# Squares of a residual stream folded on GpSimd before a TensorE column sum

### What does this kernel compute?

```python
def rms_norm(x, g):
    x32 = x.astype(jnp.float32)
    y = x32 * lax.rsqrt(jnp.mean(x32 * x32, axis=-1, keepdims=True) + EPS)
    return (y * g.astype(jnp.float32)).astype(x.dtype)

for i in range(DEPTH):
    u = rms_norm(h, g_mix_pre[i])
    y = ...  # stick-breaking attention in layer 0, dilated attention in layer 1
    h = h + rms_norm(y, g_mix_post[i])
    u = rms_norm(h, g_ffn_pre[i])
    f = jnp.square(jax.nn.relu(u @ w_ff_in[i])) @ w_ff_out[i]
    h = h + rms_norm(f, g_ffn_post[i])
    gate = jax.nn.sigmoid(rms_norm(h, g_ple[i]) @ w_ple_gate[i])
    h = h + (p[i] @ w_ple[i]) * gate
```

### What does the change do?

GpSimd copies the squares of g = 0 into `lnv` and adds those of g = 1, 2 and 3 to it. TensorE no longer sums after each g; behind the first group of columns it waits for the last add and sums `lnv` with two matmuls. ScalarE, before it overwrites a buffer of squares, waits for GpSimd's reading of it instead of TensorE's. The entry to the second block is unchanged.

```diff
+            def folded_sums(i):
+
+                pe.wait_ge(*at("pool_folded", (i, 3)))
+                for j in range(2):
+                    last = mm(ps[:, 4, 0:S], ones, lnv[:, j * S:(j + 1) * S], j == 0, j == 1)
+                last.then_inc(*up("stat_summed", (i, 3)))
...
-                                if g == 0 and "sums" in p and j == 1 and kk in (3, 5):
-                                    square_sums(p["sums"], kk // 2 - 1)
...
                         if g == 0 and "sums" in p:
-                            square_sums(p["sums"], 2)
-                            square_sums(p["sums"], 3)
+                            folded_sums(p["sums"])
...
+        @block.gpsimd
+        def _(pool):
...
+            for p in phases:
+                if p["kind"] not in ("join", "scale"):
+                    continue
+                i = p["i"]
+                for g in range(4):
+                    pool.wait_ge(*at("stat_squares", (i, g)))
+                    if g == 0:
+                        nc.gpsimd.tensor_copy(lnv[:, :], sq[:, 0, :]).then_inc(*up("pool_folded", (i, g)))
+                    else:
+                        pool.wait_ge(*own())
+                        nc.gpsimd.tensor_tensor(lnv[:, :], lnv[:, :], sq[:, g % 2, :], ALU.add).then_inc(*up("pool_folded", (i, g)))
...
             def residual_squares(i, g):
 
                 if g >= 2:
-                    act.wait_ge(*at("stat_summed", (i, g - 2)))
+                    act.wait_ge(*(at("stat_summed", (i, g - 2)) if i == entry_i else at("pool_folded", (i, g - 2))))
                 act.wait_ge(*own())
                 nc.scalar.activation(sq[:, g % 2, :].rearrange("p (t c) -> p t c", t=2), h[:, 2 * g:2 * g + 2, 0:S], ACT.Square).then_inc(
                     *up("stat_squares", (i, g)))
```

More of the change, by code:

```diff
@@ L138 @@
  normed moved rotated swapped scores weights_exp weights_normed turned turned_copied attended
- ple_done max_ready fail_ready fail_summed stick_weights masked mod_taken mod_added mod_rows mod_turned mod_kept gated_silu tiles_ready squares_folded half_moved""".split()
+ ple_done max_ready fail_ready fail_summed stick_weights masked mod_taken mod_added mod_rows mod_turned mod_kept gated_silu tiles_ready squares_folded half_moved pool_step pool_folded""".split()
 def build(nc, A, out, noted, dry_stop=None):
@@ L1167, in _, with up, own @@
                 C.end("tensor", i)
+        @block.gpsimd
+        def _(pool):
+            def up(family, key=None):
+                return C.sems[family], C.raised("pool", family, key)
+            def own():
+                return C.sems[C.last["pool"][0]], C.last["pool"][1]
+            for p in phases:
[9 more added lines that the diff above has]
+                        nc.gpsimd.tensor_tensor(lnv[:, :], lnv[:, :], sq[:, g % 2, :], ALU.add).then_inc(*up("pool_folded", (i, g)))
         @block.scalar
```

### What does the profiler show before the change?

The page is one execution under the profiler, slowest core; times in us unless marked ns, Lnnn a source line. Parts: engine busy times, 40 slices in busy tenths (PEclk is TensorE's granted clock), DMA queues, the critical chain, the costliest instruction groups (busy, mean ns, idle before and its releaser), DMA issues.

```text
span 1781.2 us, 25178 instructions
## 1 busy us (share of the span) xinstructions
PE 1684.7 (95%) x9916; PEld 1429.3 (80%) x9916; DVE 1225.2 (69%) x1479; ACT 917.5 (52%) x1184; POOL 0.2 (0%) x4
## 2 busy tenths in 40 slices
PE   7979999999998999999989899999999989999998
PEld 5857888988876888889765768888888867789997
DVE  6955778777875778666577359776567655677754
ACT  6475664464437665467457353331233264665552
POOL 0000000000000000000000000000000000000000
PEclk9999999999999999999989999999999999999999
DMA  7913557745651456633140216446644422145551
GB/s 252 299 49 95 163 186 258 238 152 193 201 166 49 148 189 225 213 102 121 38 136 1 67 55 211 154 134 223 221 147 157 162 70 87 39 130 188 187 181 58
DMA packets 240470, 264.75 MB, mean 149 GB/s; under 512 B 7007, under 2 KB 218978, under 8 KB 240354
## 3 DMA queue, kind: packets, MB, share of 16 engines
q1 hardware_dynamic: 238428, 258.84, 44.5%
q10 hardware_dynamic: 1926, 4.32, 0.7%
HBM read 262.08 MB, written 1.05 MB: 148 GB/s over the span
## 4 chain that ended last, share of the span: by engine, by line
PE 76%; ACT 11%; DVE 10%; issue 2%; DMA 0%; ACTq 0%; DVEq 0%
PE ps L718 75%; ACT whi L1191 2%; DVE wlo L1796 2%; ACT y L1579 1%; DVE pr L2332 1%; ACT u L1582 1%; DVE small L2321 1%; DVE y L2082 1%; ACT pr L1727 1%; PE ps L1122 1%; ACT u L1370 0%; ACT sbl L1688 0%; ACT sbe L1684 0%; ACT sbt L1682 0%; DVE rstd L1986 0%
## 5 line engine op out<-in xcount | busy, mean ns | idle before, releaser
L718 PE MATMUL ps<-u,whi 128*128 128x512 f32 (+1 forms) x3472 | 895.5, 341 | 22.8 <-DVE u L2143 5.8
L718 PEld LDWEIGHTS ps<-u,whi 128*128 128x128 f32 x3472 | 596.7, 190 | 117.5 <-issue 16.4
L718 PE MATMUL ps<-u,wlo 128*128 128x256 f32 (+1 forms) x2116 | 648.7, 307 | 0.0
L1796 DVE TENSOR_TENSOR wlo<-raw,whi 128x2048 fp32r<-128x2048 f32 (+6 forms) x212 | 454.0, 2141 | 207.4 <-ACT whi L1191 199.5
L1191 ACT ACTIVATE whi<-raw 128x2048 fp32r<-128x2048 f32 (+6 forms) x212 | 380.7, 1796 | 221.2 <-PE ps L718 202.7
L718 PEld LDWEIGHTS ps<-u,wlo 128*128 128x128 f32 x2116 | 402.2, 190 | 19.6
L718 PE MATMUL ps<-hid,whi 128*128 128x512 f32 (+1 forms) x1212 | 353.6, 363 | 0.0
L718 PE MATMUL ps<-hid,wlo 128*128 128x256 f32 (+1 forms) x864 | 261.9, 303 | 0.0
L718 PEld LDWEIGHTS ps<-hid,whi 128*128 128x128 f32 x1212 | 216.2, 189 | 40.0 <-issue 3.4
L718 PEld LDWEIGHTS ps<-hid,wlo 128*128 128x128 f32 x864 | 163.5, 189 | 7.0
L2082 DVE SCALAR_TENSOR_TENSOR y<-idle_half,cc,y 128x1024 f32<-128x1024 f32 x70 | 89.9, 1285 | 4.9
(11 more groups left out here) (264 smaller groups left out, 1628.9 us busy)
## 6 DMA issues: line engine op xcount, KB each, us to landing
raw<-in_ffn_w_up SPq DMA_DIRECT2D x44, 1024.0 KB, 5.1
raw<-in_w_ff_in SPq DMA_DIRECT2D x32, 1024.0 KB, 5.3
raw<-in_w_ff_out SPq DMA_DIRECT2D x32, 1024.0 KB, 5.0
modw<-in_w_mod SPq DMA_DIRECT2D x112, 256.0 KB, 4.1
idle_half<-in_w_mod SPq DMA_DIRECT2D x80, 256.0 KB, 3.4
raw<-in_w_in_dil SPq DMA_DIRECT2D x18, 1024.0 KB, 5.2
raw<-in_w_in_sb SPq DMA_DIRECT2D x12, 1024.0 KB, 7.9
raw<-in_w_ple_gate SPq DMA_DIRECT2D x8, 1024.0 KB, 4.9
```

The lines of the kernel that those rows point to most:

```text
L718: return pe.matmul(out_, lhsT, rhs, start=start, stop=stop, skip_group_check=True)
L1796: nc.vector.tensor_tensor(wlo[:, s % SPLIT, 0:n], raw[:, c["r"] % RAW, 0:n], whi[:, s % SPLIT, 0:n].bitcast(F32), ALU.subtract).then_inc(* ...
```

### How long did it take before?

| | |
|---|---|
| time, median of 3 | 1780.71 us (1779.12 to 1784.82) |
| span of the profiled execution | 1781.2 us |
| TensorE matmuls (PE) | 1684.7 us busy, 95% |
| TensorE weight loads (PEld) | 1429.3 us, 80% |
| VectorE (DVE) | 1225.2 us, 69% |
| ScalarE (ACT) | 917.5 us, 52% |
| GpSimd (POOL) | 0.2 us, 4 instructions |
| mean granted TensorE clock | 0.986 of full speed |

### Faster or slower?

New time over old: 1.0100, so slower.

The kernel with the change took 1798.44 us (1794.48 to 1804.43, 4 runs) against 1781.78 us (1779.12 to 1784.82, 4 runs) before it: 16.7 us more, a ratio of 1.0100 with a 95% interval of 1.0073 to 1.0127. It is slower, by 1%. The profiled execution took 1794.48 us, with a span of 1792.5 us.

The account below looks back on a forecast made before the run. TensorE, busy for 95% of the span, was taken to bound the kernel, waiting at five boundaries for VectorE's and ScalarE's operands. The terms 4 x 1.5 + 5 x 0.7, near 9 us of loss, led to 1789 us, range 1778 to 1801.

Parts of the forecast that it names:

- what bounds the boundary is VectorE and ScalarE by turns: At the five boundaries, TensorE waits for operands that VectorE and ScalarE make by turns.
- the first four matmuls are nearly free: At each boundary, the first two pairs of sums run between operands that come late anyway, so removing them gains little.
- a pair behind the group, 0.95 us, is worth 4.7 us in five boundaries: At each boundary's end, one pair of sums less on the path would give 0.95 us, five times 4.7 us.
- an add is once to twice VectorE's 0.69 us: GpSimd's add, in no row before the change, was estimated at once to twice the 0.69 us VectorE takes.
- the last add, held up by the split: In four of five boundaries, GpSimd's last add waits for VectorE's 2.29 us split; pair ends 1.2 to 1.9 us later.
- the earlier adds hold up VectorE by 0.7 us per boundary: In all five boundaries, GpSimd's earlier adds delay VectorE's operands by some 0.7 us each, counted as 5 x 0.7.
- nothing but these 0.7 us comes on top in the third boundary: The split's delay was counted in four of five boundaries; the remaining one got only the earlier adds' 0.7 us.
- Two squares ended together and two adds followed in a row: Exception to the chain of square, add and pair nearly paying when undisturbed; no size of its own in the sum.

### Why the direction of the prediction was right and its size half of what came

The forecast was 1789 us, 8 us slower than the time before as it was known then; the kernel became 16.7 us slower.

**The main cause.** The kernel became 16.7 us slower (1798.44 against 1781.78 us) because GpSimd's adds and VectorE's instructions with two SBUF inputs shut each other out, at the five boundaries where TensorE waits for what VectorE and ScalarE make. A GpSimd add of 128x512 takes 1.28 us alone. VectorE's `h<-h,y`, 0.69 us alone, took 1.7 us beside it; GpSimd's last add took 3.28 us beside VectorE's weight split of 2.29 us. The five boundaries grew by 17.05 us. With a copy and two adds per boundary put beside the kernel before, on a constant tile and done long before anything asked for them, it was already 7.1 us slower (ratio 1.0040, interval 1.0025 to 1.0055); with memsets instead, which read nothing, no loss was to be measured (1.0011, interval 0.9998 to 1.0023).

**That what bounds the boundary is VectorE and ScalarE by turns, and the first four matmuls are nearly free: right in four of five.** With six of the eight matmuls taken away and no GpSimd, ScalarE's last pair of operands started 7.99 us into the first boundary, against 7.98 us before. In the fourth it started 0.83 us earlier, because ScalarE had waited there for TensorE's sums.

**That a pair behind the group, 0.95 us, is worth 4.7 us in five boundaries: nearly right in the boundaries, not in the time.** That same run shortened the boundaries by 4.06 us, of which 0.83 us come from the earlier operands of the fourth and only 0.12 us from the third. The kernel did not get faster (ratio 1.0007, interval 0.9993 to 1.0020). TensorE waited 1.6 us more for the weight splits behind the boundaries, and its mean clock was 0.9856 instead of 0.9886, worth 3 us by an estimate from the times and clocks of all executions. With constant matmuls put back at four of the six places the clock stayed low and the gain did not come out either (1.0015, interval 1.0002 to 1.0028). Why the clock is lower stays open.

**That an add is once to twice VectorE's 0.69 us: right.** It is 1.28 us, 1.9 times. The Trainium skill, "GPSIMD Engine Reference", section "4.1 Engine selection", says about twice for two inputs; the trace agrees.

**That the last add, held up by the split, makes four of five boundaries 1.2 to 1.9 us longer: right in the boundary.** TensorE waited 2.41 to 2.45 us for it in these four, and the stretch from ScalarE's last pair of operands to its Ln grew by 1.7 to 1.8 us each, 7.15 us in sum where the forecast had 6. In time it is worth 3 to 5.5 us: without the last add, with four matmuls behind the group, the kernel took 1792.43 against 1778.69 us. With the split put behind the add instead, TensorE's wait for the add fell to 0.41 or 0.42 us in three of the boundaries, but TensorE waited 2.6 us more for the split's weights, and the time was not measurably better (ratio 1.0095, interval 1.0078 to 1.0113).

**That the earlier adds hold up VectorE by 0.7 us per boundary: the step that failed, in its size.** ScalarE's last pair of operands started 0.94 to 2.37 us later in each of the five, 7.8 us in sum where the forecast had 3.5. Its 0.7 us is about one VectorE add (0.69 us); what VectorE loses is most of the length of GpSimd's add (1.28 us), and in most boundaries more than once. In the joins behind an attention both adds meet an `h<-h,y`, since the square that starts an add and the operand that frees VectorE for `h<-h,y` end within 0.15 us of each other. Each of these hits costs 1.0 us, and the copy costs another 0.3 us. In the joins before a gate one add catches an `h<-h,y` (1.0 us) and one a `u` (0.5 us). VectorE hands the delay to ScalarE's operands and these to TensorE.

**That nothing but these 0.7 us comes on top in the third boundary: wrong.** It had no split beside its adds, as forecast, but it was 3.05 us longer. Its operands came 0.94 us later: an `h<-h,y` took 1.64 us beside an add of 1.75 us. The other 2.11 us have two causes. Two squares ended together and two adds followed in a row, for which TensorE waited 0.86 us; the forecast named this case and gave it no term. And TensorE's clock, which it had not reckoned with, was at 0.50 from 415.8 to 422.7, so that the two matmuls of the sum took 2.07 us instead of 1.13 us.

In sum: the forecast had 3.5 us for the earlier adds, 6 us for the last one in four boundaries and nothing for it in the third. The boundaries grew by 7.8, 7.15 and 2.11 us in these places. That their sum of 17.05 us is so near the 16.7 us of the kernel is partly luck. The two profiled executions, with mean clocks of 0.986 and 0.987, differ by 11.3 us only, and how much of the 16.7 us came by the clock is not shown: it was 0.979 to 0.987 over the four executions of the change.

### What carries over to other kernels?

Before work is moved to an idle GpSimd, list what VectorE does at the same moments: if VectorE reads two SBUF tensors there, the two engines take turns, and an instruction of GpSimd that starts first and reads SBUF costs VectorE most of its length (1.0 us for an add of 1.28 us here). Moving work off a busy TensorE gains nothing where the matmuls stand in gaps that other engines make. And a chain of small steps at a stage boundary, where three engines hand over to each other, is a bad place for a fourth: a delay of one is handed on to the next. A gain in one stretch, too, has to be looked for in the time of the whole kernel, for the engine that arrives earlier may wait for something else.

### What did the runs show of the hardware?

- A GpSimd add (128x512 float32, two inputs) takes 1.28 us, a copy 0.61 us and a memset 0.53 us.
- An add or a copy on GpSimd and a VectorE instruction with two SBUF inputs run one after the other, also where they share no tile: the one that starts first keeps its length (an `h<-h,y` that began 0.19 us before an add took 0.69 us, the add 1.64 us). A memset on GpSimd held no `h<-h,y` up (0.69 and 0.70 us). ScalarE's instructions kept their length beside the adds (507 to 512 ns for a `u`, 507 to 511 before).
- The recorded length of the one that is held includes its standing still: 3.28 us for an add of 1.28 us. Such a length is how the exclusion is seen in this profile; the view of waits names only the engines that then wait for the late result (TensorE 10.6 us for the last adds).
- Where two splits stood back to back (second, fourth and fifth boundary), the held add ran between them, and the second split then took 3.17 us instead of 2.29 us.
- After a stretch in which TensorE had been busy for 1.58 of 4 us, its granted clock fell to 0.50, and the same two matmuls took 2.07 us instead of 1.13 us; after another with 1.55 of 4 us it did not fall.
- The mean granted clock differs between kernels by a little and counts: 0.9886 over nineteen executions of the kernel before and 0.9856 over ten of the one with six matmuls per boundary removed, where 0.001 goes with 0.9 us (an estimate from the 105 executions of all runs).
